# Four token sums and one row normalisation moved inside VectorE's feature jobs

### Which function is being tuned?

```python
h = rms_norm(x, norm1_g) * (1 + scale1) + shift1
z = h @ w_in                      # cb, cc, cx, q, k, v, gc, ga: 1024 columns each
y_conv = (cb * short_conv3(cc * cx, conv_w)) @ w_conv_out
...                               # q, k, v -> differential attention -> o
o = rms_norm(o, subln_g) * (1.0 - lam_init)          # per head
y_attn = o.reshape(b, l, V_COLS) @ w_attn_out
mixed = jax.nn.sigmoid(gc) * y_conv + jax.nn.sigmoid(ga) * y_attn
x = x + gate1 * (mixed @ w_o)     # then norm, routing and 16 experts
```

### What was edited?

The four `deep_token_sums(th, hT, ...)` are no longer made ahead of feature job 0. Sums 0 and 1 are made in `between(0)` of job 0, sums 2 and 3 in `between(1)` of job 0, in both places after the squares of `o`. The normalisation `o_norm(i)` of the five tiles was placed at `2 * q + step` = 10, 11, 11, 12, 13; it is placed at 9, 10, 11, 12, 13. So `o_norm(0)`, with the reciprocal ahead of it, moves from `between(0)` of job 5 to `between(1)` of job 4, and `o_norm(1)` from `between(1)` to `between(0)` of job 5.

```diff
@@ -1693,9 +1693,11 @@
                     if q and FEATURES[(q - 1) // 2][0] == "cx":
                         n = 4 * FEATURES[(q - 1) // 2][1] + (q - 1) % 2 + 2 * step
                         conv(n, step)
-                    for i, when in enumerate((10, 11, 11, 12, 13)):
-                        if 2 * q + step == when:
-                            o_norm(i)
+                    if 2 * q + step in (9, 10, 11, 12, 13):
+                        o_norm(2 * q + step - 9)
+                    if q == 0:
+                        for n in range(2 * step, 2 * step + 2):
+                            deep_token_sums(th, hT, n, s_th)
                     if j == FCHUNK[("gc", 1)]:
                         deep_token_sums(tu, uT, 2 * (q % 2) + step, s_tu)
                     if j == FCHUNK[("ga", 1)]:
@@ -1713,8 +1715,6 @@
 
                 return between
 
-            for step in range(4):
-                deep_token_sums(th, hT, step, s_th)
             for q in range(FJOBS):
                 feature_job(q, work_between(q))
             dve.wait_ge(s_rbias, 1)
```

### What does the profiler show before the change?

One profiled execution on the slowest core, in us unless ns is written; L12 is line 12 of the kernel. 1 busy time (PEld: TensorE's weight loads), 2 busy tenths in 40 slices (PEclk: granted clock), 3 DMA queues, 4 the chain that ended last, 5 costly groups with the idle time before them and its releaser, 6 DMA issues.

```text
span 1187.1 us, 15083 instructions
## 1 busy us (share of the span) xinstructions
PE 1135.3 (96%) x5942; PEld 718.2 (61%) x5943; DVE 569.9 (48%) x1114; ACT 229.2 (19%) x492; POOL 391.7 (33%) x345
## 2 busy tenths in 40 slices
PE   3999999999999999999999999999979999999995
PEld 1667777777777777777777777755544333333432
DVE  3554478455796695385444445636672121211121
ACT  4222356122571002001100010001121011111000
POOL 1475500469004444345444444100011133222222
PEclk9999999999999999999999999999969999999998
DMA  9955120022200222222212226441169999999972
GB/s 353 340 200 192 45 80 1 18 71 80 81 1 1 72 71 72 71 71 71 71 71 71 71 71 230 178 159 54 71 255 404 414 405 413 395 412 405 398 298 29
DMA packets 54007, 200.88 MB, mean 169 GB/s; under 512 B 5616, under 2 KB 6192, under 8 KB 47792
## 3 DMA queue, kind: packets, MB, share of 16 engines
q1 hardware_dynamic: 47056, 185.20, 40.4%
q0 software_dynamic: 6272, 13.13, 4.3%
q10 hardware_dynamic: 608, 1.58, 0.3%
HBM read 189.36 MB, written 18.91 MB: 175 GB/s over the span
## 4 chain that ended last, share of the span: by engine, by line
PE 87%; DMA 8%; DVE 3%; SPq 1%; issue 0%; ACT 0%; POOLq 0%; POOL 0%; DVEq 0%
PE psum L2375 30%; PE psum L2158 12%; PE psum L2575 6%; PE psum L2462 5%; PE psum L2394 4%; DMA weight_ring<-in_w 4%; PE psum L2279 4%; PE psum L2135 4%; PE psum L2339 3%; DMA arena<-in_w 2%; PE psum L2651 2%; PE psum L2637 2%; PE psum L2599 2%; PE psum L2577 2%; PE psum L2083 2%; PE psum L2313 1%
## 5 line engine op out<-in xcount | busy, mean ns | idle before, releaser
L2375 PE MATMUL psum<-arena,weight_ring 128*128 128x320 f32 x864 | 238.7, 432 | 0.0
L808 POOL TENSOR_TENSOR weight_ring<-weight_ring 128x512 f32<-128x512 f32 x80 | 105.1, 1314 | 300.3 <-PE psum L2375 123.2
L2375 PEld LDWEIGHTS psum<-arena,weight_ring 128*128 128x128 f32 x864 | 163.1, 190 | 65.6
L2375 PE MATMUL psum<-x,weight_ring 128*128 128x320 f32 x480 | 133.1, 432 | 0.0
L2375 PEld LDWEIGHTS psum<-x,weight_ring 128*128 128x128 f32 x480 | 90.7, 190 | 37.0
L809 POOL TENSOR_TENSOR weight_ring<-weight_ring 128x512 f32<-128x512 f32 x80 | 110.8, 1385 | 0.0
L2158 PE MATMUL psum<-weight_ring,x 128*128 128x256 f32 x384 | 88.0, 380 | 0.0
L2575 PE MATMUL psum<-weight_ring,arena 128*32 128x512 f32 x512 | 77.3, 593 | 3.2 <-DMA weight_ring<-in_w 2.1
L2158 PEld LDWEIGHTS psum<-weight_ring,x 128*128 128x128 f32 x384 | 71.7, 190 | 11.3 <-issue 1.9
L1616 DVE TENSOR_TENSOR arena<-psum,arena 128x320 f32<-128x320 f32 x96 | 45.7, 487 | 59.2 <-PE psum L2375 58.6
L2462 PE MATMUL psum<-weight_ring,arena 128*128 128x512 f32 x160 | 72.0, 597 | 0.5 <-DVE arena L1682 0.5
(11 more groups left out here) (360 smaller groups left out, 1730.1 us busy)
## 6 DMA issues: line engine op xcount, KB each, us to landing
arena<-in_w SPq DMA_DIRECT2D x22, 2048.0 KB, 19.7
weight_ring<-in_w SPq DMA_DIRECT2D x21, 2048.0 KB, 24.7
weight_ring<-in_w_in SPq DMA_DIRECT2D x15, 2048.0 KB, 8.5
arena<-in_w_ada SPq DMA_DIRECT2D x6, 2048.0 KB, 13.0
x<-in_w SPq DMA_DIRECT2D x5, 2048.0 KB, 24.9
x<-in_x_sample SPq DMA_DIRECT2D x2, 2048.0 KB, 12.2
arena<-in_w_ada SPq DMA_DIRECT2D x4, 1024.0 KB, 14.4
weight_ring<-in_w_ada SPq DMA_DIRECT2D x4, 1024.0 KB, 14.3
```

Of the source, the lines that this page charges most:

```text
L808: nc.gpsimd.tensor_tensor(out[:, 0:2], a_[:, 0:2], b_[:, 0:2], op)
L2375: last = mm(out, w[:, k, :], src[:, k, :], start=(k == 0), stop=(k == 3))
```

### How long did it take before?

| | |
|---|---|
| median of 3 runs | 1187.16 us (1186.78 to 1188.92) |
| profiled execution, its own time | 1188.92 us |
| its span in the profile | 1187.1 us |
| PE busy | 1135.3 us (96%) |
| DVE busy | 569.9 us (48%) |
| POOL busy | 391.7 us (33%) |
| ACT busy | 229.2 us (19%) |
| chain that ended last | PE 87%, DMA 8%, DVE 3% |
| its largest line | L2375 (feature products), 30% |

### Faster or slower?

New time over old: 1.0069, so slower.

The changed kernel took 1195.07 us (median of 4 runs, 1194.98 to 1198.37) against 1186.97 us (1186.54 to 1188.92) for the kernel before: ratio 1.0069, 95% interval 1.0050 to 1.0088. It is slower by 8.1 us, where 4.1 us were forecast, and lies above the range. The profiled execution took 1194.57 us, with a span of 1192.8 us.

The account below looks back on a forecast made before the run. The prediction took TensorE, running without a wait from 362 to 752 us, as the bound: 1187.2 + 3.6 (wait in job 0) + 0.5 (wait in job 4) = 1191.3 us, range 1188.8 to 1193.2 us.

Parts of the forecast that it names:

- From 362 to 752 us TensorE is the chain, so nothing can be gained and only new waits count: From 362 to 752 us TensorE runs without a wait, so work taken off VectorE gains nothing; only new waits cost.
- the thinned job 5: Job 5, relieved of normalisation work: claimed to gain nothing, since TensorE didn't wait in it.
- The sums end 1.4 to 4.6 us too late, likeliest 3.6: Job 0, deep product: TensorE waits for the four moved sums, stretched beside GpSimd, 1.4 to 4.6 us, likeliest 3.6.
- the 1.4 us that the sums were to be late even undisturbed: Job 0: undisturbed, the sums end at 376.6 us, while TensorE wants them at 375.2, a wait of 1.4 us.
- a wait of TensorE was priced at its own length only: Jobs 0 and 4: the forecast added only the waits themselves, 3.6 and 0.5 us, to 1187.2 us.
- The moved normalisation leaves 0.5 us of wait in job 4, between 0 and 1.2: Job 4, read of `p5`: reciprocal and `o_norm(0)` ahead of it, 1.8 us against 1.4 slack, about 0.5 us wait.
- Everything later is released by work behind TensorE, so the delay is kept: After both waits: all later work, expert loads too, follows TensorE, so the added 3.6 and 0.5 us stay.
- the job 4 term: Job 4: the forecast's second wait, about 0.5 us, between 0 and 1.2, from the moved reciprocal and `o_norm(0)`.

### Why was the prediction wrong: right cause, but the wait's second price was left out?

The measured outcome, 8.1 us slower, has one main cause: four token sums that used to be made in idle time of VectorE now stand in job 0, where they are stretched by GpSimd and come 4.25 us too late for TensorE, whose clock then falls to half, which makes the product behind the wait 2.44 us longer. With the sums in their new place and GpSimd held back until they were made, the kernel took 1.0002 of the time before, the loss in job 0 was gone, and 1.07 us in the trace were left.

- **"From 362 to 752 us TensorE is the chain, so nothing can be gained and only new waits count": right.** All of the loss arose in two waits of TensorE, and the thinned job 5 gave nothing back.
- **"The sums end 1.4 to 4.6 us too late, likeliest 3.6": right, slightly low.** TensorE waited 4.25 us. The four sums took 0.84, 1.44, 0.98 and 0.90 us instead of 0.49 each. The squares of `o` between them were stretched too: one that had taken 0.68 us took 1.35, since the shifted sequence met other GpSimd instructions. That displacement, 0.67 us, was not in the sum; the stretch of the sums themselves was, with 2.2 us, and they measured 4.16 - 4 x 0.49 = 2.2 us. The bounds were added up wrongly: with 0.3 to 1.0 us lost by each of four sums, the stretch is 1.2 to 4.0 us and not 1.2 to 3, and 1.4 + 3 is 4.4 and not 4.6. That didn't decide the outcome: with 1.4 + 4.0 = 5.4 us of wait and 1.2 us in job 4 the upper end would have been 1193.8 us, still under the measured 1195.07. And the 1.4 us that the sums were to be late even undisturbed still had stretched squares in them: with GpSimd held back nothing was late. The Trainium skill names this cause ("GPSIMD Engine Reference", section Specifications): GpSimd shares its SBUF interfaces with VectorE, and VectorE's instructions with two SBUF inputs contend. The trace agrees: with GpSimd idle the same operations took 0.68 and 0.49 us.
- **The step that failed: a wait of TensorE was priced at its own length only.** During the 4.25 us of idling the granted clock fell from 1.00 to 0.50 (2.4 to 1.2 GHz), and the deep product behind it (`p4` of job 0, which needs the token sums) took 6.44 us instead of 3.80, which adds 2.64 us, the largest term that the forecast lacked. With TensorE given two more rounds of a product it had just made to fill the wait, the deep product started equally late, but at a clock of 1.00, and took 4.00 us: 2.44 us are the clock's, and 0.20 us come with the late start. The Trainium skill describes this gate ("TensorE: Matmul & The Clock Gate", section "Part 1: The HAM clock gate"): idle, the array's clock drops to 1.2 GHz, and it returns after a time of work. The trace agrees: 0.50 while idle and for most of the deep product, 1.00 again from shortly before its end.
- **"The moved normalisation leaves 0.5 us of wait in job 4, between 0 and 1.2": right in kind, low.** `o_norm(0)` took 1.80 us beside GpSimd, not 1.2 to 1.6; with the reciprocal the read that frees the bank came about 2.1 us later against 1.3 us of slack, so TensorE waited 0.83 us, and the products behind took 0.27 us more than before: 1.10 us. Of the 0.27 us, 0.26 are that products behind a wait don't overlap with the ones ahead of it (0.16) and that the first eight matmuls took 2.42 us instead of 2.32.
- **"Everything later is released by work behind TensorE, so the delay is kept": right.** 7.99 us at the first transpose, 7.98 us at the output projection, 8.1 us in the timed difference.

In numbers: forecast 3.6 + 0.5 = 4.1 us; measured 4.25 + 2.64 + 1.10 = 7.99 us. Of the 3.9 us missed, 2.64 are the longer deep product (2.44 of them the clock), 0.65 the wait, 0.60 the job 4 term.

The chain of waits named a weight sum of GpSimd as what TensorE waited for. That was misleading. The last token sum ended 0.10 us before TensorE started, in the changed kernel (378.00 and 378.10) as in the one with the sums ahead of the squares (376.68 and 376.78), and in the latter GpSimd hadn't made the named sums yet. With GpSimd held back, TensorE started the deep product without any wait, while GpSimd was still at its first sum. The order of sums and squares is itself worth about 5 us: sums ahead of the squares, the kernel took 1.0023 of the time before; behind them, 1.0069. With the sums ahead the wait was 1.35 us, and the clock stayed up.

The clock's price isn't a constant. With only the sums moved, and the normalisation left in its old place, the same wait of 4.25 us was followed by a deep product of 5.72 us instead of 6.44. There the clock fell not while TensorE stood idle but about 1 us after it had started again, so less of the product ran at 0.50. What decides when it falls is open: no run here shows it.

### What carries over to other kernels?

An operation that runs in an idle gap of its engine is free; moving it to where another engine waits for its result turns it into time, so compare when it will end with when it is wanted, with durations taken from a stretch in which the same neighbours are active. When the bottleneck is TensorE, ask whether a new wait lets its clock fall, and if so price it as the wait plus the time lost at half clock behind it: here 4.25 us of wait cost about 1.9 to 2.6 us more, and 1.35 us of wait cost 0.24 us more, none of it the clock's. If the wait can't be avoided, make it short. When the profile names a releaser, check its end time and what the program really waits for: the instruction that ended 0.1 us before the start is the better candidate.

### What did the runs show of the hardware?

- After idling of 4.25 us TensorE's granted clock fell from 1.00 to 0.50 in both kernels that had it, and the 28 matmuls behind it took 6.44 and 5.72 us instead of 3.80. In one it fell while TensorE stood idle, in the other about 1 us after the matmuls had started again. Idling of 1.35 us left it at 1.00.
- VectorE's 128x320 float32 `TENSOR_TENSOR` on two SBUF operands took 0.48 to 0.49 us alone. Beside GpSimd's `TENSOR_TENSOR` on 128x512 or 128x256 it took 0.84 to 1.50 us in seven of the eight cases in the changed kernel and in the one with the sums first, and 0.48 us in the eighth. The reduction with one SBUF operand stayed at 0.69 us in both.
